# Negated maxima of a head's two halves: one instruction over both score banks

### What is the reference?

```python
def diff_attend(q, k, v, q_pos, k_pos, lam):
    s = jnp.einsum('ntkgch,nskch->nkgcts', q, k, preferred_element_type=jnp.float32) * SCALE
    mask = k_pos[None, :] <= q_pos[:, None]
    s = jnp.where(mask, s, -jnp.inf)
    p = jax.nn.softmax(s, axis=-1)
    a = p[:, :, :, 0] - lam * p[:, :, :, 1]
    return jnp.einsum('nkgts,nskv->ntkgv', a, v.astype(jnp.float32))
```

### Which lines change?

One VectorE reduction reads both banks as a 128 x 2 x width tile and writes two maxima, where two read one bank each. It waits for the scores of both halves, and signals once; the exponentials and the combined minimum wait for that one signal.

```diff
--- before.py
+++ after.py
@@ -1533,6 +1533,10 @@
         def score_ap(x, n, c):
             return ps[:, 2 * (unit_of(x, n) % 2) + c, 0:width(x, n)]
 
+        def score_pair(x, n):
+            b = 2 * (unit_of(x, n) % 2)
+            return ps[:, b:b + 2, 0:width(x, n)]
+
         def stat(x, c0, n=1, step=1):
             return stats[:, x % NX, c0:c0 + (n - 1) * step + 1:step]
 
@@ -1671,7 +1675,7 @@
 
                 def exp(g, x, n, c):
                     if n == 0:
-                        act.wait_ge(mx_done, 2 * NU * g + 2 * unit_of(x, n) + c + 1)
+                        act.wait_ge(mx_done, NU * g + unit_of(x, n) + 1)
                     else:
                         act.wait_ge(run_done, 4 * GH * g + wides(x) + 1)
                     if n == 0 and c == 0 and x >= QT:
@@ -1757,12 +1761,11 @@
 
                 def maxes(g, x, n):
                     u = unit_of(x, n)
-                    for c in range(2):
-                        dve.wait_ge(s_done, 2 * NU * g + 2 * u + c + 1)
-                        dve.tensor_reduce(stat(x, N_NM + 2 * c + n), score_ap(x, n, c), AX.X, ALU.max,
-                                          negate=True).then_inc(mx_done, 1)
+                    dve.wait_ge(s_done, 2 * NU * g + 2 * u + 2)
+                    dve.tensor_reduce(stat(x, N_NM + n, 2, 2), score_pair(x, n), AX.X, ALU.max,
+                                      negate=True).then_inc(mx_done, 1)
                     if n == 1:
-                        dve.wait_ge(mx_done, 2 * NU * g + 2 * u + 2)
+                        dve.wait_ge(mx_done, NU * g + u + 1)
                         dve.tensor_reduce(stat(x, N_RUN, 2), stat_pairs(x, N_NM), AX.X, ALU.min).then_inc(run_done, 1)
 
                 def coefficients(g, x):
```

### What did one profiled run look like?

The page is one execution under the profiler, slowest core; times in us unless marked ns, Lnnn a source line. Parts: engine busy times, 40 slices in busy tenths (PEclk is TensorE's granted clock), DMA queues, the critical chain, the costliest instruction groups (busy, mean ns, idle before and its releaser), DMA issues. The chain is left out here.

```text
span 2381.3 us, 38450 instructions
## 1 busy us (share of the span) xinstructions
PE 2128.5 (89%) x13067; PEld 1923.6 (81%) x13067; DVE 1181.2 (50%) x2199; ACT 1025.4 (43%) x1961; POOL 1346.5 (57%) x810
## 2 busy tenths in 40 slices
PE   5999999999539998999989997888888887998998
PEld 5999999999429998999889995656656665666998
DVE  4698898898876003222200004765757673346001
ACT  5555555555554112111112115776767773224111
POOL 3799999999954234334411226776777771225233
PEclk7999999999759998999999997898879898998999
DMA  7121211212124213232222322001000006872221
GB/s 251 45 62 61 66 53 54 62 53 62 43 91 146 69 55 118 72 98 72 81 91 90 107 95 93 19 19 38 19 29 19 10 15 190 259 256 63 64 80 73
DMA packets 182073, 192.98 MB, mean 81 GB/s; under 512 B 11434, under 2 KB 147059, under 8 KB 181331
## 3 DMA queue, kind: packets, MB, share of 16 engines
q1 hardware_dynamic: 181952, 191.48, 25.5%
HBM read 145.52 MB, written 47.63 MB: 81 GB/s over the span
## 5 line engine op out<-in xcount | busy, mean ns | idle before, releaser
L223 POOL TENSOR_TENSOR w_lo<-w_raw,w_hi 128x1024 fp32r<-128x1024 f32 x116 | 280.7, 2421 | 599.5 <-ACT w_hi L219 599.5
L243 PE MATMUL ps<-Hhi,w_hi 128*128 128x352 f32 x1704 | 559.8, 329 | 18.7 <-POOL w_lo L223 12.1
L243 PE MATMUL ps<-Hhi,w_lo 128*128 128x352 f32 x1704 | 548.5, 322 | 0.0
L243 PE MATMUL ps<-Hlo,w_hi 128*128 128x352 f32 x1704 | 548.3, 322 | 0.0
L219 ACT ACTIVATE w_hi<-w_raw 128x1024 fp32r<-128x1024 f32 x116 | 122.1, 1053 | 660.3 <-PE ps L243 243.5
L787 DVE SCALAR_TENSOR_TENSOR ps<-U,dww,ps 128x512 f32<-128x512 f32 x608 | 402.9, 742 | 0.0
L701 POOL TENSOR_TENSOR pool_acc<-pool_acc,prod 128x1024 f32<-128x1024 f32 x144 | 346.5, 2406 | 31.0 <-ACT prod L648 22.7
L243 PEld LDWEIGHTS ps<-Hhi,w_hi 128*128 128x128 f32 x1704 | 321.4, 189 | 28.4 <-POOL w_lo L223 18.8
L243 PEld LDWEIGHTS ps<-Hlo,w_hi 128*128 128x128 f32 x1704 | 321.9, 189 | 2.2
L243 PEld LDWEIGHTS ps<-Hhi,w_lo 128*128 128x128 f32 x1704 | 321.2, 188 | 0.0
L648 ACT ACTIVATE prod<-U,dww 128x1024 f32<-128x1024 f32 x176 | 197.0, 1147 | 250.0 <-POOL pool_acc L701 143.5
(11 more groups left out here) (249 smaller groups left out, 3922.3 us busy)
## 6 DMA issues: line engine op xcount, KB each, us to landing
w_raw<-conv_w_in SPq DMA_DIRECT2D x48, 512.0 KB, 3.9
w_raw<-attn_w_in SPq DMA_DIRECT2D x40, 512.0 KB, 4.6
kpage<-cache_k SPq DMA_DIRECT2D x64, 256.0 KB, 3.0
vpage<-cache_v SPq DMA_DIRECT2D x64, 256.0 KB
res<-Y SPq DMA_DIRECT2D x2, 4224.0 KB, 16.7
gate<-sg SPq DMA_DIRECT2D x16, 528.0 KB, 4.0
sgl<-gate SPq DMA_DIRECT2D x16, 528.0 KB, 4.5
xres<-res SPq DMA_DIRECT2D x16, 528.0 KB, 3.9
```

The costliest lines, as they stand in the source:

```text
L223: pool.tensor_tensor(wlo[s][:, :, :], raw[s][:, :, :], whi[s][:, :, :].bitcast(F32), ALU.subtract).then_inc(w_lo, 1)
L243: mm = pe.matmul(ps[:, 3 * dst + c, 0:CH], w[:, k, :], r(k)[:, c * CH:(c + 1) * CH], start=start and k == 0 and w is whi[s] and r is rhs_h ...
```

### How long did it take before?

| | before |
|---|---|
| time, median of 3 runs | 2389.41 us (2389.21 to 2389.46) |
| profiled execution, span from first to last instruction | 2381.3 us |
| busy TensorE / VectorE / ScalarE / GpSimd, whole span | 89% / 50% / 43% / 57% |
| maxima (L1762), from the first's start to the last's | 1453.2 to 1961.2 us |
| busy TensorE / VectorE / ScalarE / GpSimd, 1430 to 1970 us | 460.2 / 349.1 / 387.9 / 402.0 of 540 us |

### What did the forecast say?

No engine is full in the prompt attention; a ring of scores, maximum and exponential bounds it. 8 us of waits plus perhaps 4 of near misses, less 5 at best, gave about +7 us: 2396 us, range 2384 to 2410.

### Did it help?

Slower: a run takes 0.97% more time than it did.

| | before | after |
|---|---|---|
| time, median | 2389.31 us (2387.55 to 2389.46, 4 runs) | 2410.98 us (2406.88 to 2413.41, 4 runs) |
| ratio, 95% interval | | 1.0097 [1.0081, 1.0113] |
| profiled execution's own time; its span | not recorded; 2381.3 us | 2412.37; 2410.6 us |
| first to last exponential of the prompt attention | 509.2 us | 532.9 us |
| mean granted clock in that stretch | 0.86 | 0.82 |

The kernel became 0.97% slower, 21.7 us, where 7 us more were forecast. In the profiled executions the span grew by 29.3 us and the attention by 23.7 us; the rest lies in other stages, which the change does not touch.

What follows compares the result with a forecast made beforehand.

Steps and rivals of the forecast that it cites:

- The ring: Prompt attention: scores, maximum, exponential, scores two units later; TensorE waits 14.1 us in 33 waits for exponentials freeing a score bank.
- Duration and delay of one unit: Merged maximum takes 1214 ns; in 128 of 192 units the first exponential starts 0.53 us later at 512 columns.
- The later start of the maximum: VectorE's merged maximum starts about 0.1 us later, as it waits for both halves' scores.
- The way to the other side: VectorE reaches low parts sooner, ScalarE's idle time absorbs the later start: about 2381 us; faster by over 0.2%: chance 0.15.
- 8 us of longer waits: TensorE at the second score bank: 33 waits for the exponential x 0.5 us, about half in first units, cost 8 us.
- 4 of near misses: TensorE at the score banks: some near misses add perhaps 4 us.
- 5 back: VectorE gets to its low parts sooner: 65 waits x 0.08, 5 us less at best.

### Why the direction was right and the size was not

**Main cause.** The exponential of a head's first half needs only the first half's maximum. In the merged instruction it has to wait for both, 0.45 us longer at 512 columns. With two separate maxima and only that wait added the kernel took 2412.0 us, against 2387.3 us before, 24.7 us more; with the change it took 2411.0 us, 21.7 us more. That accounts for the whole loss.

**The ring, right.** The forecast put the cost on the ring of scores, maximum, exponential and the score bank two units later. TensorE's waits for a score bank rose from 14.1 us in 33 places to 20.9 us in 60.

**Duration and delay of one unit, right.** 1214 ns and 0.53 us later were assumed; 1221 ns and 0.45 us were found. The later start of the maximum, waiting for both halves' scores, cost 2.7 us when it was tried alone, within the noise of that comparison (ratio 0.9998 to 1.0034).

**The way to the other side, right to be given a small chance.** It held that a shorter pair of maxima frees VectorE for the low parts that TensorE waits for longest. That wait went from 39.5 us to 36.9 in the attention, and to 38.0 over the whole execution. With the maxima merged in the second units alone, where this delays nothing, the kernel became 6.9 us faster, and level when extra matmuls held TensorE's clock up (2358.2 against 2358.1 us).

**The term that failed: all of TensorE's loss was counted as waiting.** The sum was 8 us of longer waits, 4 of near misses and 5 back, 7 in all. That is close to what the change costs at an unchanged clock: about 8 us, both by two kernels with extra matmuls that kept the low clock to 47 and 49 us (4.7 us between them, and 3.4 us hidden by these matmuls) and by the mean lengths of the steps that ran wholly at the high clock. That the sum came so near is in part luck: TensorE's waits for a score bank grew by 6.8 us where 8 and 4 had been put, and 1.5 to 2.6 us came back where 5 had been. The rest, about 14 of 21.7 us, is a term that the sum did not have: the low granted clock held for 190 us of the attention where it had held for 142. A head has 12 steps, one for each unit of scores, and its fifth and sixth now hold longer gaps. In 8 heads of 16, where it was 1, the clock is at half in the seventh step, behind these gaps, and the dense values matmuls of that step then take 0.63 us instead of 0.39. That step averaged 3.26 us instead of 2.63, though at the high clock it takes 2.70 in both; over 16 heads that alone is 10 us in the profiled executions. With extra matmuls around these gaps the clock dropped there in one head instead of 8. TensorE's rows show 20.3 us more busy time for the same matmuls and 3.5 us more idle time. By an estimate from these numbers 48 us more at the low clock cost 14 us, 0.3 us each.

**What showed it before the change.** The granted clock was 0.86 in the attention, though TensorE's longest wait for another engine's data inside it was 2.0 us. The stage already paid for its gaps: 30 extra matmuls a head whose result nobody reads, placed in the gaps at the start of 14 heads, took the low time from 142 to 64 us and the kernel from 2389.8 to 2356.3 us. A forecast for such a stage has to price a new gap twice, once as a wait and once by what the clock does behind it; in this kernel 8 us of waits became 21.7.

**What stays open.** The split between clock and waits rests on one pair of kernels whose intervals overlap, and on step means with few heads at the high clock in the steps at a head's start. Why the clock fell behind the same gaps in some heads and not in others is not shown. With the exponentials delayed only in the tiles of over 512 keys, the kernel took 10.8 us more: 8 us by its steps at the high clock, and the rest is less certain, as the low clock rose by 24 us in the seventh step and was 21 us shorter in the second and third in the one profile.

### What carries over to other kernels?

Merging two small instructions into one saves their fixed cost (here 0.06 us a pair, 1.29 to 1.23) but holds the first result back until the second is done (here 0.45 us); merge where the consumer needs both, and not where it starts with the first. In a stage whose granted clock is below 1.0, read the clock of the stretch and the busy time of unchanged matmuls beside the waits: a small wait in a ring can cost more than its length, here nearly three times. And where such a stage has gaps of about a us at fixed places, try matmuls that depend on nothing in them first; here they were worth more than the change at stake.

### What did the runs show of the hardware that had not been expected?

Independent matmuls made the kernel faster by 1.3% (2356.3 against 2389.8 us), because they kept the clock up: there are 420 more of them, and TensorE's busy time in the attention still fell from 438.8 to 429.5 us, with 64 us at the low clock instead of 142. Also, the kernel before, which had varied by 2 us over its first 4 runs, ranged from 2375.3 to 2397.5 us over the later sessions.
